# Input tokens loaded first, transposes between conditioning groups, and ScalarE in the entry stage of an encoder layer

### Which function is being tuned?

```python
# D_MODEL = 1024; 512 prompt tokens and 64 sample tokens, one conditioning vector c for each stream
hp = _layer_norm(x_prompt, ln_in_g, ln_in_b)
hs = _layer_norm(x_sample, ln_in_g, ln_in_b)
...
mod = jax.nn.silu(c) @ w_ada + b_ada                       # w_ada (1024, 6144)
sh1, sc1, gt1, sh2, sc2, gt2 = jnp.split(mod[:, None, :], 6, axis=-1)
h = x * (1 + sc1) + sh1
z = h @ w_in                                               # then attention, gMLP, w_o, LN, PEER, LN
```

### What was edited?

The loads of x are issued by SyncE ahead of the weights, and no longer by GpSimd behind the constants. The constants are loaded in two parts, the second after the last conditioning block was used. TensorE takes one conditioning group, two transposed blocks, a group, three blocks, a group, three blocks, and the last group. ScalarE evacuates the odd transposed blocks and modulates blocks 3, 5 and 7; it loads the table of the square root early. VectorE evacuates the even blocks, modulates the other five and makes the low parts of all eight; GpSimd makes none of them. An evacuation is one instruction of 576 elements where it was two of 512 and 64.

```diff
@@ sync engine
+            for t, (t0, n) in enumerate(TILES):
+                src = a["x_prompt"][t0:t0 + n] if t < SAMPLE else a["x_sample"]
+                sp.dma_start(x_tok[0:n, t], src).then_inc(s_x[t], 16)
             for name in ORDER:
                 stream(name, a[stem(name)][FIRST[name]:])
@@ gpsimd
-            pool.dma_start(consts[:], a["consts"]).then_inc(s_const, 16)
-            for t, (t0, n) in enumerate(TILES):
-                src = a["x_prompt"][t0:t0 + n] if t < SAMPLE else a["x_sample"]
-                pool.dma_start(x_tok[0:n, t], src).then_inc(s_x[t], 16)
+            pool.dma_start(consts[:, 0:C_COS], a["consts"][:, 0:C_COS]).then_inc(s_const, 16)
+            pool.wait_ge(s_const, 16)
+            pool.wait_ge(s["adaused"], ORDER["ada"])
+            pool.dma_start(consts[:, C_COS:], a["consts"][:, C_COS:]).then_inc(s_const, 16)
...
-            low_blocks(tmp, "hhi", KD)
@@ tensor engine
-            for g in range(3):
+            def opening_ada(g):
                 ada_rows(g)
                 if g == 0:
                     pe.wait_ge(s["var"], 1)
                 ada_columns(g, ps[:, 0, 8 * g:8 * g + 8])
 
+            opening_ada(0)
             pe.wait_ge(s_const, 16)
             pe.wait_ge(s["xn"], NT)
             for k in range(KD):
+                if k in (2, 5):
+                    opening_ada(1 + k // 3)
                 if k >= 3:
-                    pe.wait_ge(s["x0e"], k - 2)
+                    pe.wait_ge(s["x0o" if (k - 3) % 2 else "x0e"], (k - 3) // 2 + 1)
...
-            ada_rows(3)
-            ada_columns(3, ps[:, 0, 24:32])
+            opening_ada(3)
@@ linear, tensor engine
-                            if first and half == 0 and ready is not None:
+                            if first and half == 0 and ready == "h":
+                                pe.wait_ge(s["hlo"], k + 1)
+                            elif first and half == 0 and ready is not None:
@@ scalar engine
-            for g in range(ORDER["ada"] // 4):
-                if g == 2:
-                    act.wait_ge(s["var"], 2)
-                    f(std[:], rstd[:], ACT.Sqrt).then_inc(s["std"], 1)
-                ada_copy(g)
+            def x0_block(k):
+                act.wait_ge(s["xT"], k + 1)
+                b0 = 1 + 2 * (k % 3)
+                f(x0T[:, k], ps[:, b0:b0 + 2, :].rearrange("p b n -> p (b n)")[:, 0:T], ACT.Identity,
+                  bias=vec("ln_in_b", k), scale=vec("ln_in_g", k)).then_inc(s["x0o"], 1)
+
+            f(rowsum[:, 31:32], silu_pad[:, 0, 2:3], ACT.Sqrt)
+            act.wait_ge(s["var"], 2)
+            f(std[:], rstd[:], ACT.Sqrt).then_inc(s["std"], 1)
+            ada_copy(0)
+            x0_block(1)
+            ada_copy(1)
+            x0_block(3)
+            ada_copy(2)
+            x0_block(5)
+            x0_block(7)
+            ada_copy(3)
...
+            def input_high(k):
+                if k in BY_ACT:
+                    act.wait_ge(s["x0o"], KD // 2 + BY_ACT.index(k) + 1)
+                else:
+                    act.wait_ge(s["h32"], BY_DVE.index(k) + 1)
+                f(act_hi[:, k], tmp[:, k]).then_inc(s["hhi"], 1)
+
+            def input_block(k):
+                for c0, c1, c in ((0, SEQ, 0), (SEQ, T, 1)):
+                    ins = f(tmp[:, k, c0:c1], x0T[:, k, c0:c1], ACT.Identity, bias=mod[:, SH1 + k, c:c + 1],
+                            scale=mod[:, SC1 + k, c:c + 1])
+                ins.then_inc(s["x0o"], 1)
+
             first_high("w_in")
-            for k in range(KD):
-                act.wait_ge(s["h32"], k + 1)
-                f(act_hi[:, k], tmp[:, k]).then_inc(s["hhi"], 1)
+            act.wait_ge(s["mod"], 1)
+            act.wait_ge(s["x0o"], KD // 2)
+            for k, high in zip(BY_ACT, ((0, 1), (2, 3), (4, 5, 6, 7))):   # BY_ACT = (3, 5, 7)
+                input_block(k)
+                for j in high:
+                    input_high(j)
@@ vector engine
-            for k in range(KD):
+            for k in range(0, KD, 2):
                 dve.wait_ge(s["xT"], k + 1)
                 b0 = 1 + 2 * (k % 3)
-                v.tensor_scalar(x0T[:, k, 0:SEQ], ps[:, b0, :], vec("ln_in_g", k), vec("ln_in_b", k), ALU.mult, ALU.add)
-                v.tensor_scalar(x0T[:, k, SEQ:T], ps[:, b0 + 1, 0:DEC], vec("ln_in_g", k), vec("ln_in_b", k),
-                                ALU.mult, ALU.add).then_inc(s["x0e"], 1)
+                v.tensor_scalar(x0T[:, k], ps[:, b0:b0 + 2, :].rearrange("p b n -> p (b n)")[:, 0:T], vec("ln_in_g", k),
+                                vec("ln_in_b", k), ALU.mult, ALU.add).then_inc(s["x0e"], 1)
...
-            for k in range(KD):
+            def input_low(k):
+                dve.wait_ge(s["hhi"], k + 1)
+                v.tensor_tensor(act_lo[:, k], tmp[:, k], act_hi[:, k].bitcast(F32), ALU.subtract).then_inc(s["hlo"], 1)
+
+            for i, k in enumerate(BY_DVE):                                # BY_DVE = [0, 1, 2, 4, 6]
                 modulate(tmp, x0T, k, mod[:, SC1:SC1 + KD], mod[:, SH1:SH1 + KD]).then_inc(s["h32"], 1)
-                if k % 2:
-                    dve.wait_ge(s["hhi"], k)
-                    v.tensor_tensor(act_lo[:, k - 1], tmp[:, k - 1], act_hi[:, k - 1].bitcast(F32),
-                                    ALU.subtract).then_inc(s["hlo"], 1)
+                if i >= 2:
+                    input_low(i - 2)
+            for k in range(len(BY_DVE) - 2, KD):
+                input_low(k)
```

More of the change, by code:

```diff
@@ L346, in build @@
         s_dve = sem("own_dve")
-        names = """lo_odd silu adaused adaev adat var std xn xT x0e mod h32 hhi hlo whi wlo wused evac sqz rowsA
-            cqrow vmean vc2 vvar vvarr vn cqn cqhi cqlo ckvn swap rot gsum gsumev kmm kev vmm vev vtt vte gmm bt sc
+        names = """lo_odd silu adaused adaev adat var std xn xT x0e x0o mod h32 hhi hlo whi wlo wused evac sqz rowsA
+            cqrow vsum vc2 vvarr vn cqn cqhi cqlo ckvn swap rot gsum gsumev kmm kev vmm vev vtt vte gmm bt sc
             mx ex pn pt pte pv pve rowsB rowr sqa sqb mhi mlo m mean1 rc1 sq1 var1 varr h2 h2hi h2lo smm h2t
@@ L372, in build @@
         G_PQ = SPLIT_AT["w_pq"]
-        ODD = dict(h=0, cq=KD // 2, m=KD // 2 + QK // 2)
+        ODD = dict(cq=0, m=QK // 2)
+        BY_ACT = (3, 5, 7)
+        BY_DVE = [k for k in range(KD) if k not in BY_ACT]
         MIX = list(range(HEADS, KD)) + list(range(HEADS))
@@ L591, in _ @@
             low_parts("w_pq2")
+            pool.wait_ge(s_const, 32)
             def offsets(r):
@@ L762, in _ @@
             pe.wait_ge(s["cqrow"], 2)
-            column_sums(6, z, range(Z_GV, Z_GV + GH)).then_inc(s["vmean"], 1)
+            column_sums(6, z, range(Z_GV, Z_GV + GH)).then_inc(s["vsum"], 1)
             def v_squares():
                 pe.wait_ge(s["vc2"], 1)
-                column_sums(4, tmp, range(GH)).then_inc(s["vvar"], 1)
+                column_sums(4, tmp, range(GH)).then_inc(s["vsum"], 1)
             def swapped_kr():
@@ L1539, in modulate @@
                 return ins
-            dve.wait_ge(s["x0e"], KD)
-            for k in range(KD):
+            dve.wait_ge(s["x0e"], KD // 2)
+            dve.wait_ge(s["x0o"], KD // 2)
+            def input_low(k):
+                dve.wait_ge(s["hhi"], k + 1)
+                v.tensor_tensor(act_lo[:, k], tmp[:, k], act_hi[:, k].bitcast(F32), ALU.subtract).then_inc(s["hlo"], 1)
+            for i, k in enumerate(BY_DVE):
                 modulate(tmp, x0T, k, mod[:, SC1:SC1 + KD], mod[:, SH1:SH1 + KD]).then_inc(s["h32"], 1)
-                if k % 2:
-                    dve.wait_ge(s["hhi"], k)
-                    v.tensor_tensor(act_lo[:, k - 1], tmp[:, k - 1], act_hi[:, k - 1].bitcast(F32),
-                                    ALU.subtract).then_inc(s["hlo"], 1)
+                if i >= 2:
+                    input_low(i - 2)
+            for k in range(len(BY_DVE) - 2, KD):
+                input_low(k)
             def linear(name, extra=None, done=1):
@@ L1574, in low_rank_squares @@
                 if isinstance(b, int) and b == 0:
-                    dve.wait_ge(s["hlo"], KD // 2)
-                    dve.wait_ge(s["lo_odd"], ODD["cq"])
+                    dve.wait_ge(s["hlo"], KD)
                 v.tensor_tensor(tmp[:, b], z[:, b], z[:, b], ALU.mult).then_inc(s["sqz"], 1)
@@ L1599, in _ @@
             dve.wait_ge(s["lo_odd"], ODD["m"])
-            dve.wait_ge(s["vmean"], 1)
+            dve.wait_ge(s["vsum"], 1)
             step(v.tensor_scalar(row(2), pair(6), 1.0 / (GH * P), None, ALU.mult))
@@ L1607, in _ @@
             ins.then_inc(s["vc2"], 1)
-            dve.wait_ge(s["vvar"], 1)
+            dve.wait_ge(s["vsum"], 2)
             v.tensor_scalar(row(3), pair(4), 1.0 / (GH * P), EPS, ALU.mult, ALU.add).then_inc(s["vvarr"], 1)
@@ L1617, in _ @@
             ins.then_inc(s["vn"], 1)
+            dve.wait_ge(s_const, 32)
             dve.wait_ge(s["swap"], 1)
```

### Where does the old version spend its time?

One profiled execution on the slowest core, in us unless ns is written; L12 is line 12 of the kernel. 1 busy time (PEld: TensorE's weight loads), 2 busy tenths in 40 slices (PEclk: granted clock), 3 DMA queues, 4 the chain that ended last, 5 costly groups with the idle time before them and its releaser, 6 DMA issues.

```text
span 1823.8 us, 28375 instructions
## 1 busy us (share of the span) xinstructions
PE 1719.2 (94%) x9512; PEld 1510.5 (83%) x9512; DVE 1430.0 (78%) x2794; ACT 679.1 (37%) x956; POOL 836.3 (46%) x633
## 2 busy tenths in 40 slices
PE   6799898998899999988999999999999999999995
PEld 2799854777899888887988989898898989889894
DVE  4422714464677999988998988989899999999997
ACT  1322233332321456677333333333333333333333
POOL 1113311021222557687655555455555555555554
PEclk7799987989899999999999999999999999999997
DMA  7312204322321444557999999999999999999992
GB/s 264 104 70 67 90 20 151 115 82 77 120 70 59 143 139 147 213 211 293 374 397 394 389 380 373 377 385 368 389 353 396 380 376 375 378 383 367 386 334 86
DMA packets 169446, 459.37 MB, mean 252 GB/s; under 512 B 14048, under 2 KB 71280, under 8 KB 167696
## 3 DMA queue, kind: packets, MB, share of 16 engines
q1 hardware_dynamic: 110272, 224.36, 35.1%
q0 software_dynamic: 57360, 208.72, 29.8%
q10 hardware_dynamic: 1728, 25.17, 3.3%
HBM read 423.24 MB, written 34.68 MB: 251 GB/s over the span
## 4 chain that ended last, share of the span: by engine, by line
PE 82%; DVE 9%; ACT 4%; DMA 2%; POOL 1%; issue 1%; ACTq 0%; SPq 0%; DVEq 0%; POOLq 0%
PE ps L657 80%; ACT piece L1158 3%; DMA w_raw<-ada 1%; PE ps L700 1%; ACT act_hi L1158 0%; PE ps L932 0%; DVE stats L2049 0%; POOL e_lo L605 0%; POOL act_lo L544 0%; DMA w_raw<-peer_uT 0%; DVE y_tok L2047 0%; DVE ps L1867 0%; DVE hit L1864 0%; DVE hit L1877 0%; DVE hit L1879 0%
## 5 line engine op out<-in xcount | busy, mean ns | idle before, releaser
L657 PE MATMUL ps<-act_hi,w_hi 128*128 128x384 f32 (+1 forms) x1480 | 479.3, 324 | 16.2 <-DVE act_lo L1546 8.1
L657 PE MATMUL ps<-act_hi,w_lo 128*128 128x384 f32 (+1 forms) x1480 | 472.8, 319 | 0.0
L657 PE MATMUL ps<-act_lo,w_hi 128*128 128x384 f32 (+1 forms) x1480 | 472.6, 319 | 0.0
L608 POOL DMA_INDIRECT gath<-peer_v,idx x192 | 261.5, 1362 | 202.8 <-DVE f_full L1961 156.8
L608 POOL DMA_INDIRECT gath<-peer_u,idx x192 | 250.1, 1303 | 198.6 <-DVE act L1956 166.8
L657 PEld LDWEIGHTS ps<-act_hi,w_hi 128*128 128x128 f32 x1480 | 282.9, 191 | 24.5 <-issue 11.6
L657 PE MATMUL ps<-v_hi,ga_lo 128*128 128x512 f32 x768 | 300.7, 392 | 0.0
L657 PE MATMUL ps<-v_lo,ga_hi 128*128 128x512 f32 x768 | 300.4, 391 | 0.0
L657 PE MATMUL ps<-v_hi,ga_hi 128*128 128x512 f32 x768 | 298.7, 389 | 0.0
L657 PEld LDWEIGHTS ps<-act_lo,w_hi 128*128 128x128 f32 x1480 | 283.1, 191 | 4.1
L657 PEld LDWEIGHTS ps<-act_hi,w_lo 128*128 128x128 f32 x1480 | 283.0, 191 | 0.0
(11 more groups left out here) (280 smaller groups left out, 2716.9 us busy)
## 6 DMA issues: line engine op xcount, KB each, us to landing
w_raw<-peer_uT SPq DMA_DIRECT2D x128, 512.0 KB, 6.9
v_raw<-peer_v SPq DMA_DIRECT2D x96, 512.0 KB, 8.5
w_raw<-ada SPq DMA_DIRECT2D x48, 512.0 KB, 4.4
dense_gates<-piece ACTq DMA_DIRECT2D x12, 2048.0 KB, 6.6
g_in<-dense_gates SPq DMA_DIRECT2D x31, 768.0 KB, 14.7
w_raw<-peer_v SPq DMA_DIRECT2D x32, 512.0 KB, 6.8
w_raw<-w_in SPq DMA_DIRECT2D x17, 512.0 KB, 3.3
w_raw<-w_pq SPq DMA_DIRECT2D x16, 512.0 KB, 3.7
```

Of the source, the lines that this page charges most:

```text
L608: pool.indirect_dma_start(out=gath[:, u % GB, :], out_offset=None, in_=table, in_offset=bass.IndirectOffsetOnAxis(ap=idx12[:, par, u:u + 1 ...
L657: return nc.tensor.matmul(out, lhsT, rhs, start=start, stop=stop)
```

### How long did it take before?

| | |
|---|---|
| time, median of 3 runs | 1826.13 us (1826.09 to 1830.76) |
| time of the profiled execution | 1825.59 us |
| its span | 1823.8 us |
| TensorE matmul busy | 1719.2 us (94%) |
| VectorE busy | 1430.0 us (78%) |
| GpSimd busy | 836.3 us (46%) |
| ScalarE busy | 679.1 us (37%) |
| the chain that ended last, TensorE's share | 82% |

### What was predicted before the run?

The prediction took TensorE to bound the kernel almost throughout, so opening savings would pass on nearly whole: 6.5 us at the scale plus about 4 us at the input, together about 10 of 1826.1 us, giving 1816 us, between 1811 and 1820.5.

### Faster or slower?

Run time went down by 0.5%.

The changed kernel took 1816.97 us (median of 20 runs, 1811.94 to 1824.99) against 1827.42 us for the kernel before (20 runs, 1819.76 to 1831.34). The ratio is 0.995, with a 95% interval of 0.9938 to 0.9962: 6.9 to 11.3 us less (1827.4 times 0.0038 and 0.0062).

What follows compares the result with a forecast made beforehand.

Steps and rivals of the forecast that it cites:

- first term: In the opening: scale and shift ready near 41.5 us, against a first modulate at 48.08 us before; 6.5 us saved.
- second term: In the input stage, first modulate to last wait, 16.2 us before: about 4 us saved.
- x normalised by 17 us: In the opening: x loaded first in about 5.7 us, statistics from 4 to 12.5 us, normalised tokens by about 17 us.
- From there TensorE alone sets the scale, ready at 41.5 us: After normalised x: the opening waits for TensorE's transposes and three conditioning groups, scale and shift ready near 41.5 us.
- The 24.3 us of the sum: On TensorE's path: transposes 9.71 us, three conditioning groups each about 3.22 us of matmuls and 1.65 us for copy and columns.
- a little ahead: Conditioning weights, 8.4 MB, need 20 us behind x and stay slightly ahead of TensorE, though the four-slot ring stalls during transposes.
- its way to a slower kernel: Ring full during transposes, groups wait some 5 us each, scale at about 56 us, kernel 1830 us; slower given chance 0.03.
- The first modulate 6.5 us sooner: At the end of conditioning: scale and shift near 41.5 us, where the first modulate stood at 48.08 us before.
- The input stage saves about 4 us: From first modulate to last wait: VectorE 9.7 us, perhaps 12.5 us disturbed by GpSimd, ScalarE about 10 us; 16.2 us before.

### Why was the prediction right in its sum and wrong in its terms?

The prediction was 1816 us, 10 us less, and the kernel took 1816.97, 6.9 to 11.3 us less. The sum held; its first term did not, and a larger second term and one that was left out filled the gap. That they filled it so closely was luck.

**Main cause.** The gain comes from the input stage, between the conditioning scale and the first full run of the input projection: GpSimd no longer makes half of the low parts of the input (what rounding leaves over), and ScalarE modulates three of eight blocks. That stage alone, put on the kernel before, gave a ratio of 0.9951 (0.9932 to 0.9971), about as much as the whole change with 0.995; by medians it is 6.9 us of 10.45. The new order of loads and transposes alone gave 0.9983 (0.997 to 0.9996), 3.0 us by medians. In the traces the last of the eight input blocks reaches TensorE at 57.83 us in place of 64.24.

**x normalised by 17 us: failed, 20.75.** The statistics were to start at 4 us and started at 7.91. The first tile of x was there sooner, but ahead of them in VectorE's program stood a small reduction that waited for the constants, ready at 7.75 us. With that reduction moved behind the statistics they began at 4.45 us and x was normalised at 18.04; the scale gained only 1.07 us by it.

**From there TensorE alone sets the scale, ready at 41.5 us: failed, 45.40.** The 24.3 us of the sum for transposes and three conditioning groups came out, 24.5 us from the first transpose to the scale (20.89 to 45.40), but by two errors that cancel. The transposes took about 7.9 us and not 9.71; the granted clock was 0.80 in this stretch, and 0.55 during the transposes before. The matmuls of the three groups took 3.6, 3.7 and 4.2 us and not 3.22 each, since the weights were not "a little ahead" in the last two: SyncE can load a block only when TensorE has left one of the four slots of the ring, and the last block landed 6.89 us after its issue. So the 3.9 us by which the scale missed 41.5 stand ahead of the transposes, which began at 20.89 us. Nor would x at 17 us have mended it: the sum left out the first conditioning group, whose weights come behind x and which held TensorE from 12.68 to 19.43 us. With the transposes right behind it the scale would come near 43.9 us (an estimate, 19.43 and 24.5). That is why 2.7 us at the normalised x gave only 1.07 at the scale. The stall of the ring, which the prediction named as its way to a slower kernel, was there, and smaller: the scale was 2.2 us sooner than before, neither 6.5 sooner nor 8 later.

**The first modulate 6.5 us sooner: failed, 0.48 us later.** The 2.2 us were lost at the next step. A VectorE step of 128 x 16 elements took 2.90 us and ended at 48.53, 0.05 us after GpSimd's subtraction of the first block of weights (46.14 to 48.48). With that subtraction moved to VectorE the step took 0.17 us and the first modulate came at 46.65 in place of 48.56. The kernel before had paid the same subtraction further on, in a low part on VectorE of 2.44 us where 0.76 is usual:

```profile
49.79 2.34 POOL L537 TENSOR_TENSOR w_lo<-w_raw,w_hi 128x1024 fp32r<-128x1024 f32 x1 [43.31 <-ACT w_hi L1158]
50.31 2.44 DVE L1546 TENSOR_TENSOR act_lo<-tmp,act_hi 128x576 fp32r<-128x576 f32 x1 [0.78 <-ACT act_hi L1158]
```

The Trainium skill, on the page "SBUF — State Buffer", section "Who interferes with whom", states that VectorE and GpSimd share a pair of ports as an exclusive lock, and that of GpSimd and a VectorE instruction in a mode with two ports, which a `tensor_scalar` like this step may enter, the one that is issued second is blocked for the whole instruction of the other. The traces agree with the blocking: 2.90 us against 0.17. Which of the two came first they don't show: GpSimd's record begins at 46.14, after VectorE's at 45.63, and the records of GpSimd are rough.

**The input stage saves about 4 us: right in kind, too small; it was 6.9.** From the first modulate to the last block's first matmul it fell from 16.16 us to 9.27. The sum took 9.7 us for VectorE undisturbed, which was near, but allowed up to 12.5 us for disturbance by GpSimd; there was none left in that stretch, since the one GpSimd operation had moved ahead of it, where it cost the step above. Counted from the scale, so that this operation is inside everywhere, the stage took 16.60 us before, 17.03 with the new order alone, 13.65 with VectorE making all low parts, and 12.43 with ScalarE's three modulates as well. So leaving GpSimd out of the low parts brought 3.4 us and the sharing 1.2; counted to the start of the attention stage, with the clock's earlier rise inside, 4.3 and 2.8.

**The clock: left out; about 1.9 us.** TensorE worked without a gap from 64.24 us before and from 54.10 after, and its clock rose from 0.50 to 1.00 at 68.5 and at 57.6 us. Before, the 18 matmuls that follow the last block's first one started 0.24 us apart, 4.26 us in all, at the lower level; after, 0.13 us apart, 2.4 us in all, at the higher. No run tested this alone. With the 6.4 us by which that block came sooner this makes 8.3 of the 9.0 us by which the attention stage began sooner (256.5 against 265.5).

### What carries over to other kernels?

A stage that starts sooner gains only up to the next thing that it runs into: loading x first brought the scale 2.2 us forward, and a GpSimd subtraction, which the kernel before had paid for further on, took them back there. Before splitting elementwise work between VectorE and GpSimd, compare VectorE's duration beside GpSimd and alone (two modulated blocks in 2.64 and 1.45 us here); where they differ, try leaving GpSimd out, or ScalarE as the helper. When a sum of a prediction comes out, check its terms all the same.

### What did the runs show that was not expected?

The length of the attention stage changes between executions, with the clock granted to TensorE in it: 114.7 to 115.6 us at 0.82 or 0.83 in five traces, among them the kernel before and four with a changed opening, 117.9 us at 0.79 with the new order alone and 122.7 us at 0.75 with the whole change. The rest after it stays within 1.3 us. So a single trace may hide a gain of 9 us, as that of the changed kernel did, and the 13 us between its fastest and slowest run go with the mean clock of the run (0.970 at a span of 1810.1 us, 0.961 at 1823.2). What makes an execution fall into the longer stage was not found.

A VectorE instruction of 16 elements for each partition can take 2.90 us beside a GpSimd operation, so the price of a collision follows the other engine's instruction and not the size of one's own: 2.7 us more on this step and 2.0 us more on three modulates, each beside a GpSimd subtraction of 2.3 to 2.4 us, and 1.2 us more on two modulates beside one of 1.4.
